# Compressing the paged key and value cache: 32 by 32 transposes on VectorE and a product on four row groups

## The edit

The pages are transposed by VectorE, in blocks of 32 by 32, from SBUF to SBUF: one instruction takes, for keys or values, one half of the features of every head (chunk c = 2 * kv + half), all 16 pages, 2048 elements per partition. Each block holds 32 rows, which is two segments. A block leaves the rows of a page in the partition group of 32 where they were, so the product runs on four row groups of 32 partitions: for each chunk and row of a segment four matmuls with 32 contraction rows and 128 weight columns, into four PSUM banks, and 128 moving columns in decode, 32 in the prompt. The weights are laid out for it twice as large (every 32 partitions hold a copy); those of the values take the place of the mLSTM output, which goes to device memory and comes back behind the last request. The transposes on TensorE and the copies out of PSUM are gone. GpSimd fetches the key parts and the value parts of 16 pages apart. The bias takes four row groups too.

```diff
-            for odd in range(2):
-                for kv in range(2):
-                    for half in range(2):
-                        sp.dma_start(s.w1[AD * odd:AD * (odd + 1), kv, :, half, :],
-                                     a["cmp_w1"][0, kv, STRIDE * half:STRIDE * (half + 1)].rearrange("s d e -> d s e")).then_inc(s.small_in, 16)
+            sp.dma_start(s.hmt_scratch, s.carry[:, 0:KT * TOK]).then_inc(s.hmt_moved, 16)
+
+            def load_w1(kv):
+                for row in range(0, P, QUAD):
+                    for dh in range(2):
+                        for half in range(2):
+                            sp.dma_start(s.w1[kv][row:row + QUAD, :, dh, AD * half:AD * (half + 1)],
+                                         a["cmp_w1"][0, kv, STRIDE * half:STRIDE * (half + 1), QUAD * dh:QUAD * (dh + 1)]
+                                         .rearrange("s d e -> d s e")).then_inc(s.small_in, 16)
+
+            load_w1(0)
...
             for c in range(2, 5):
                 ring.load(sp, c % 2, matrix(w_in, O_AQ + 512 * c), after=(tm_done, TILES * (c - 1)))
+                if c == 2:
+                    sp.wait_ge(s.hmt_moved, 16)
+                    load_w1(1)
...
+                    for row in range(0, P, QUAD):
+                        half, dh, at = n // 8, n // 4 % 2, 4 * (n % 4) + row // QUAD
+                        r = slice(row, row + QUAD)
+                        last = pe.matmul(s.ps[0:AD, 1 + 2 * (row // QUAD), kv:kv + 1], s.w1[kv][r, at, dh, AD * half:AD * (half + 1)],
+                                         peT[r, dh, kv, half, at:at + 1], start=n == 0, stop=n == STRIDE - 1)
...
-    def tensor_turn(self, pe, source, t, u, q):
...
-        for pg in range(4):
-            last = pe.transpose(self.bank(v)[:, P * pg:P * (pg + 1)],
-                                source(first + pg)[:, 256 * kv + P * gp:256 * kv + P * (gp + 1)], self.s.ident[:])
-        last.then_inc(self.turned, 1)
...
+    def vector_turn(self, dve, t, c):
+
+        dve.wait_ge(self.used, t * 4 + (c + 1))
+        x = self.source.rearrange("p n (v g h d) -> p n v g h d", v=2, g=G, h=2)[:, :, c // 2, :, c % 2, :]
+        out = self.xt[:, c % 2].rearrange("p s (g n y) -> p n g y s", g=G, y=2)
+        dve.transpose(out, x.rearrange("p n g (y s) -> p n g y s", y=2)).then_inc(self.turned, 1)
+
+    def tensor_mix(self, pe, t, c, piece, pieces):
+
+        s, kv, dh = self.s, c // 2, c % 2
         if piece == 0:
...
+            pe.wait_ge(self.turned, t * 4 + (c + 1))
         per = STRIDE // pieces
         for at in range(per * piece, per * (piece + 1)):
-            for o in range(2):
-                out = s.ps[:, o, 2 * n * kv:2 * n * (kv + 1)].rearrange("e (p n) -> e p n", p=2)
-                last = pe.matmul(out[:, :, self.wide * h:self.wide * (h + 1)],
-                                 s.w1[AD * o:AD * (o + 1), kv, at].rearrange("p a e -> p (a e)"),
-                                 self.xt[AD * o:AD * (o + 1), u % 2, at], start=at == 0, stop=at == STRIDE - 1)
+            for q in range(4):
+                r = slice(QUAD * q, QUAD * (q + 1))
+                last = pe.matmul(s.ps[:, q, self.wide * kv:self.wide * (kv + 1)], s.w1[kv][r, at, dh, :], self.xt[r, c % 2, at, :],
+                                 start=dh == 0 and at == 0, stop=dh == 1 and at == STRIDE - 1)
...
-    def scalar_move(self, act, t, u, q):
-        self.move(act, act.copy, self.moved, t, u, q)
-
-    def vector_move(self, dve, t, u, q):
-        self.move(dve, dve.tensor_copy, self.moved_odd, t, u, q)
...
+            sp.wait_ge(comp.used, 4 * NB + 2)
+            sp.dma_start(s.carry[:, 0:KT * TOK], s.hmt_scratch).then_inc(s.hmt_moved, 16)
+            sp.wait_ge(s.hmt_moved, 32)
...
             with pool.Fori(0, NB - 1) as i:
-                for h in range(2):
-                    pool.wait_ge(comp.turned, i * comp.turns + comp.turns // 2 * (h + 1))
-                    load_pages(pool, s, i + 1, h, later_in[h])
+                numbers = page_numbers(pool, s, i + 1)
+                for kv in range(2):
+                    pool.wait_ge(comp.turned, i * 4 + 2 * (kv + 1))
+                    load_pages(pool, s, numbers, kv, later_in[kv])
...
                 dve.tensor_reduce(nmax[:, 0:1], s.ps[0:QR, 5, 0:NCMP], X, ALU.max, negate=True).then_inc(c_max, 1)
-                move_pages(0, 1)
+                turn_pages(0)
                 dve.wait_ge(c_exp, b + 1)
...
-                move_pages(0, 3)
+                turn_pages(1)
...
-                move_pages(1, 3)
+                turn_pages(2)
                 scale(2, sw, w_exp, w_scaled)
 
                 add_mask(0)
-                move_pages(2, 1)
                 add_mask(1)
                 add_mask(2)
-                move_pages(2, 3)
+                turn_pages(3)
```

More of the change, by code:

```diff
@@ L48 @@
 DFF = 2816
+QUAD = 32
 FT = DFF // P
@@ L1390, in block_attention_turn @@
         sem = lambda name: s.semaphore(name)
-        peT = sb("position_columns", [P, 2, 2, STRIDE])
+        peT = sb("position_columns", [P, 2, 2, 2, STRIDE])
         moved_pe, turned_pe, turned, freed, summed = [sem(n) for n in (
@@ L1405, in _ @@
         def _(pe):
-            pe.wait_ge(s.small_in, 16 * 10)
-            for odd in range(2):
-                last = pe.matmul(s.ps[AD * odd:AD * (odd + 1), 0, 0:AD], s.pe_rows[:], s.ident[0:AD, 0:AD], start=True, stop=True)
+            pe.wait_ge(s.small_in, 16 * 34)
+            for row in range(0, P, QUAD):
+                for dh in range(2):
+                    last = pe.matmul(s.ps[row:row + QUAD, 0, AD * dh:AD * (dh + 1)], s.pe_rows[:, QUAD * dh:QUAD * (dh + 1)],
+                                     s.ident[0:AD, 0:AD], start=True, stop=True)
             last.then_inc(turned_pe, 1)
@@ L1423, in _ @@
                 last.then_inc(turned, 1)
-            pe.wait_ge(freed, 10)
+            pe.wait_ge(freed, 12)
             for kv in range(2):
                 for n in range(STRIDE):
[L1427 to L1431, removed]
+                    for row in range(0, P, QUAD):
+                        half, dh, at = n // 8, n // 4 % 2, 4 * (n % 4) + row // QUAD
+                        r = slice(row, row + QUAD)
+                        last = pe.matmul(s.ps[0:AD, 1 + 2 * (row // QUAD), kv:kv + 1], s.w1[kv][r, at, dh, AD * half:AD * (half + 1)],
+                                         peT[r, dh, kv, half, at:at + 1], start=n == 0, stop=n == STRIDE - 1)
             last.then_inc(summed, 1)
@@ L1436, in _ @@
             dve.wait_ge(turned_pe, 1)
-            dve.tensor_copy(peT[:], s.ps[:, 0, 0:AD].rearrange("d (x h n) -> d x h n", x=2, h=2)).then_inc(moved_pe, 1)
+            dve.tensor_copy(peT[:], s.ps[:, 0, 0:P].rearrange("d (y x h n) -> d y x h n", y=2, x=2, h=2)).then_inc(moved_pe, 1)
             dve.wait_ge(summed, 1)
             dve.tensor_copy(s.pe_bias[:], s.ps[0:AD, 1, 0:2]).then_inc(moved_pe, 1)
-            dve.wait_ge(moved_pe, 2)
-            dve.tensor_tensor(s.pe_bias[:], s.pe_bias[:], s.ps[0:AD, 3, 0:2], ALU.add)
+            for n in range(1, 4):
+                dve.wait_ge(moved_pe, n + 1)
+                dve.tensor_tensor(s.pe_bias[:], s.pe_bias[:], s.ps[0:AD, 1 + 2 * n, 0:2], ALU.add).then_inc(moved_pe, 1)
         @block.scalar
@@ L1456, with __init__ @@
 class Compress:
-    def __init__(self, nc, s, ctx, name, pages, batch, banks):
+    def __init__(self, nc, s, ctx, name, pages, source):
         sb = lambda n, shape: ctx.enter_context(nc.sbuf_tensor(f"{name}_{n}", shape, F32))
[L1461 to L1467, removed]
+        self.s, self.source, self.n, self.wide = s, source, pages * P // STRIDE, 2 * pages * G
+        self.xt = sb("segments_turned", [P, 2, STRIDE, self.wide])
+        self.second = sb("second_half", [AD, 2, G * self.n + 4])
+        self.hid = sb("hidden", [AD, 2, G, self.n])
+        self.turned, self.used, self.shifted, self.added, self.gelu, self.out = [
@@ L1468, in __init__ @@
             s.semaphore(f"{name}_{n}") for n in (
-                "x_turned", "x_moved", "x_odd_moved", "x_used", "second_ready", "hidden_in_ready", "hidden_ready", "compressed")]
+                "x_turned", "x_used", "second_ready", "hidden_in_ready", "hidden_ready", "compressed")]
     def sums(self, kv, part):
[L1473 to L1477, removed]
@@ L1490, in tensor_mix, with natural @@
-    def tensor_mix(self, pe, t, u, piece, pieces):
-        s, n = self.s, self.n
-        h, kv = u // 2, u % 2
+        out = self.s.ps[AD * part:AD * (part + 1), 0:4, self.wide * kv:self.wide * (kv + 1)]
+        return out.rearrange("e a (x y) -> e a x y", y=2)
+    def natural(self, ap):
+        return ap.rearrange("e (x a y) -> e a x y", a=4, y=2)
+    def vector_turn(self, dve, t, c):
[3 more added lines that the diff above has]
+        dve.transpose(out, x.rearrange("p n g (y s) -> p n g y s", y=2)).then_inc(self.turned, 1)
@@ L1505, in tensor_mix, with tensor_first @@
         if piece == pieces - 1:
```

(93 more changed lines are left out.)

26 lines of the change are left out of this document (removed).

## The program it belongs to

```python
def compress(kv, w1, pe, w2):        # kv (B,S,2,G,d), G = 4 heads, d = 64
    nseg = S // CMP_STRIDE           # segments of 16 rows
    seg = kv[:, :nseg * CMP_STRIDE].reshape(B, nseg, CMP_STRIDE, 2, A_KV_HEADS, A_HEAD_DIM)
    first = jnp.einsum('bnskgd,ksde->bnkge', seg[:, :-1], w1[:, :CMP_STRIDE])
    second = jnp.einsum('bnskgd,ksde->bnkge', seg[:, 1:], w1[:, CMP_STRIDE:])
    pe_bias = jnp.einsum('ksd,ksde->ke', pe, w1)
    hid = jax.nn.gelu(first + second + pe_bias[:, None, :])
    return jnp.einsum('bnkge,kef->bnkgf', hid, w2)
```

## The kernel as it stood

| | |
|---|---|
| time, median of 3 runs | 2140.15 us (2138.55 to 2145.47) |
| profiled execution, span | 2137.2 us |
| TensorE matmul busy | 1976.7 us (92%) |
| TensorE weight load busy | 1434.7 us (67%) |
| VectorE busy | 800.2 us (37%) |
| ScalarE busy | 658.6 us (31%) |
| GpSimd busy | 104.1 us (5%) |
| moved by DMA | 229.67 MB, mean 107 GB/s |
| mean granted TensorE clock | 0.948 |

### Its profile

One profiled execution on the slowest core, in us unless ns is written; L12 is line 12 of the kernel. 1 busy time (PEld: TensorE's weight loads), 2 busy tenths in 40 slices (PEclk: granted clock), 3 DMA queues, 4 the chain that ended last, 5 costly groups with the idle time before them and its releaser, 6 DMA issues. The chain is left out here.

```text
span 2137.2 us, 35746 instructions
## 1 busy us (share of the span) xinstructions
PE 1976.7 (92%) x13231; PEld 1434.7 (67%) x13231; DVE 800.2 (37%) x1869; ACT 658.6 (31%) x1448; POOL 104.1 (5%) x250
## 2 busy tenths in 40 slices
PE   5999978898999899999999999699999699998998
PEld 3776435444345655566777777599987599997776
DVE  2000225454111166753444444411114545445344
ACT  2111000132000376753443443311114345455232
POOL 0000000000000000002111110000000011110000
PEclk8999999999999599999999999699999799999999
DMA  7444110474611120005656663222223032323221
GB/s 284 170 159 157 40 41 16 129 235 179 185 60 42 25 63 2 2 31 188 193 186 189 199 196 122 81 72 80 80 78 121 21 99 79 98 79 94 87 74 65
DMA packets 189411, 229.67 MB, mean 107 GB/s; under 512 B 21639, under 2 KB 142412, under 8 KB 189011
## 3 DMA queue, kind: packets, MB, share of 16 engines
q1 hardware_dynamic: 180350, 198.92, 28.8%
q0 software_dynamic: 8960, 29.37, 4.4%
HBM read 212.72 MB, written 23.85 MB: 111 GB/s over the span
## 5 line engine op out<-in xcount | busy, mean ns | idle before, releaser
L218 PE MATMUL ps<-h_high,up_split_weights 128*128 128x272 f32 x1408 | 235.9, 290 | 7.1 <-DVE h_low L206 7.1
L218 PEld LDWEIGHTS ps<-h_high,up_split_weights 128*128 128x128 f32 x1408 | 199.7, 190 | 7.2 <-issue 7.2
L256 PE MATMUL ps<-weights,h_fm 128*128 128x512 f32 (+1 forms) x400 | 173.3, 594 | 1.9 <-DVEq L1334 1.9
L2404 PE MATMUL ps<-ffn_out_split_weights,ffn_out_split_lhs 128*128 128x512 f32 (+1 forms) x660 | 156.7, 398 | 9.2 <-DVE ffn_out_split_lhs L2466 9.2
L1502 PE MATMUL ps<-dc_segments_fm,cmp_w_sb 64*128 64x128 f32 x2048 | 147.1, 283 | 0.2 <-DVE dc_segments_fm L1541 0.2
L2404 PEld LDWEIGHTS ps<-ffn_out_split_weights,ffn_out_split_lhs 128*128 128x128 f32 (+1 forms) x660 | 114.5, 175 | 48.4 <-DVE ffn_out_split_weights L178 9.4
L218 PE MATMUL ps<-h_low,up_split_weights 128*128 128x272 f32 x704 | 145.9, 289 | 0.0
L256 PEld LDWEIGHTS ps<-weights,h_fm 128*128 128x128 f32 (+1 forms) x400 | 68.8, 174 | 105.6 <-issue 105.6
L1502 PEld LDWEIGHTS ps<-dc_segments_fm,cmp_w_sb 64*128 64x128 f32 x2048 | 124.7, 187 | 21.1 <-issue 21.1
L617 PE MATMUL ps<-h_fm,weights 128*128 128x272 f32 x512 | 123.7, 401 | 1.7 <-ACTq L672 1.7
L1622 POOL DMA_DIRECT2D weights<-in_cache_cmp_kv x112 | 60.2, 537 | 1219.9 <-issue 1219.9
(11 more groups left out here) (451 smaller groups left out, 3016.5 us busy)
## 6 DMA issues: line engine op xcount, KB each, us to landing
slc_pages<-in_cache_slc_kv SPq DMA_DIRECT2D x256, 128.0 KB, 2.2
weights<-in_cache_cmp_kv POOLq DMA_DIRECT2D x112, 256.0 KB, 3.7
weights<-in_w_in SPq DMA_DIRECT2D x13, 2048.0 KB, 7.9
weights<-in_w_up SPq DMA_DIRECT2D x44, 512.0 KB, 4.9
ada_rest_weights<-in_w_ada SPq DMA_DIRECT2D x16, 1024.0 KB, 7.4
mlstm_fm_then_residual<-in_state_C SPq DMA_DIRECT2D x8, 1024.0 KB, 6.2
out_s_C<-c_new SPq DMA_DIRECT2D x8, 1024.0 KB, 8.6
win_rows<-in_cache_win_kv SPq DMA_DIRECT2D x16, 512.0 KB, 3.6
```

The lines of the kernel that those rows point to most:

```text
L218: last = pe.matmul(out(half), a[:, k, c0:c0 + P], b[:, k, half * HALF:(half + 1) * HALF], start=k == 0 and n == 0, stop=k == KT - 1 and n ...
L256: last = pe.matmul(ps[0:rows(t), (at + t) % 5, 0:width], lhs[:, k, cols(t)], w[:, k, c0:c0 + width], start=k == 0, stop=k == ktiles - 1)
L2404: last = pe.matmul(s.ps[0:rows(t), t, :], x[:, k, cols(t)], w[:, k, :], start=k0 + k == 0 and term == 0, stop=k0 + k == ktiles - 1 and ter ...
```

## Timing with the edit

The kernel now needs 2.6% more time.

The changed kernel takes 2196.69 us (median of 4 runs, 2192.93 to 2198.63) where the kernel before takes 2141.06 us (4 runs, 2138.55 to 2145.47): ratio 1.0255, 95% interval 1.024 to 1.027. It is 55.6 us slower. The profiled execution spans 2194.6 us, 57.4 more than that of before.

The account below looks back on a forecast made before the run. The prediction took TensorE's queue to bound the kernel where the change acts; its terms (+49, +19, +7, +7, +7) summed to +89 us, taken as +75, for 2215 us, range 2165 to 2260, with 0.82 for slower.

Parts of the forecast that it names:

- two row groups did not load side by side, so I expect four not to: Decode product: 512 records at 58 ns, 30 us against 15, less 8 for removed transposes: +7 us a pass.
- Removing 64 transposes: Decode loop, TensorE: 64 page transposes at about 120 ns each go away, 8 us less a pass.
- The forecast's rival: Product: weight loads of four 32-row groups overlap, about 29 ns a record, kernel near 2095 us; chance of faster 0.13.
- up to 2.8 us: Each VectorE transpose of 2048 elements, priced from 0.69 us per 512, takes up to 2.8 us.
- +1 us a pass: Decode loop: VectorE transposes ahead of the softmax chain that TensorE awaits add an estimated 1 us a pass, 7 in all.
- VectorE's busy share: Decode stage before the change: VectorE busy 22 of 50 us, while TensorE is busy 48.2.
- The prompt's compression, +19 us: Prompt's compression: 11 us for 16 transposes and 128 records becomes 30 us for 512 records at 58 ns.
- The position sums, +7 forecast: Position sums: from 128 to 256 records at 57 ns, 7 us more.
- The first request, +7 forecast: First request: 7 us more, counted apart from the seven passes of the loop.
- Fetching keys and values apart: Page fetches: they have a whole pass and stay hidden, adding nothing.
- The loop, +56 forecast with its VectorE term: Loop over requests, seven passes: +49 us for TensorE's work and +7 for VectorE's transposes.
- The sum of +75: Whole kernel: terms sum to +89 us, taken as +75 because some added records will fill waits.

## Looking back

### Why the prediction came near with the wrong cause

The main cause of the measured slowdown is VectorE, not TensorE's product: the four transposes of a pass take 14.8 us of VectorE's program order, stand ahead of the softmax steps that TensorE waits for, and behind the longest of these waits (3.25 us in a pass) the clock that TensorE is granted falls to 0.50. With the transposes cut to an eighth and everything else as changed the kernel took 2127.8 us instead of 2196.7, a pass of the loop 45.7 instead of 54.9 us, and was faster than the kernel before by 0.7%. With half of the product's records left out a pass took 54.8 us, as much as with all. The forecast had put the loss on the product; that its sum came near is luck.

**The step that failed: "two row groups did not load side by side, so I expect four not to", hence 58 ns for each of 512 records.** At full clock a record of the four groups costs 29 ns (128 records in 3.75 us). The 58 ns of two groups and the 29 of four are the same 116 ns per group, so two groups should have been side by side already, and a row of the kernel before, which I hadn't used, shows it: 8 records of the second layer, all on one group of 64 rows and with 127 weight columns, take 1.10 us at granted clock 1.00; with the last one's latency of 0.28 us taken off that is some 0.1 us each, about twice the 58 ns.

```profile
1184.13 1.10 PE L1529 MATMUL ps<-cmp_w_sb,dc_hidden 64*127 64x64 f32 x8
```

So a record of 64 rows doesn't cost 58 ns for having half the rows; it does when two groups overlap. One rate measured with one number of groups cannot tell serial loads of 55 ns from paired loads of twice that. The section "Key Properties" of the Trainium skill's page "TensorEngine Tiling (Array Packing)" says that different tiles can load weights and multiply in parallel; the 29 ns agree. So the product costs 512 x 29 = 15 us a pass at full clock, what it cost before, and not 30 (as it ran, tails and low clock included, it was busy 20.4 us a pass against 18.5). Removing 64 transposes does relieve TensorE: in the kernel whose VectorE transposes are cut to an eighth it is busy 41.5 us a pass, where it was 48.1 before (336.11/348 of 49.8). The forecast's rival, four groups that load side by side and a product that stays at 15 us, was right about TensorE, and its 2095 us was still far off, since it has nothing for what VectorE's transposes do to the waits.

**The transposes' price and place, "up to 2.8 us" and "+1 us a pass".** This was the term to enlarge. A transpose takes 3.70 us; written densely it takes 2.31, and the kernel then takes 2162.1 us. The dense price, 1.13 ns an element, is no higher than the rate of the copies I used (0.69 us for 512 elements, 1.35 ns); the write with 512 bytes from element to element is what they don't show. The section "Measured stream behaviour on trn2" of the Trainium skill's page "Vector Engine (DVE) Microarchitecture Reference" gives 1.71 ns an element for an output that hops 4 KiB at every element, and 1.05 where all is contiguous, both for another operation. The trace comes near both: 3.70 us for 2048 elements are 1.81 ns each, the dense 2.31 us are 1.13, each with the instruction's fixed part. Writing densely alone takes 34.6 us off, so the price is a large part. The place counts too: I had looked at VectorE's busy share, 22 of 50 us, but what counts is which steps stand behind the new work in its order. Cutting only the transpose ahead of the compressed softmax's division and the one ahead of the last mask took 45.4 us off, of the 69 that cutting all four takes off.

**What a wait costs when the clock falls with it.** A pass grew by 5.1 us. TensorE's work shrank by 6.6 us (48.1 to 41.5, at clocks of 0.98 and 0.94), its idle time grew by 6.5 us (from 1.7 to 8.2), and the same work took 5.2 us longer at a granted clock of 0.83 (46.7 against 41.5): -6.6 + 6.5 + 5.2 = +5.1. By this account of TensorE's time almost half of what was added in the loop is the clock and not the wait itself. Not all of it need lie on the path. In the passes compared 3.1 us do: from the scaled probabilities to the second layer, where TensorE has no gap, the same instructions took 12.25 us behind the long wait and 9.13 with all four transposes cut. The sum had no such term.

**The prompt's compression, +19 us, measured +17.7, again for another reason.** The forecast had 512 records at 58 ns; they took 54, but at granted clock 0.50 for 27 us on end. With each record moving 128 columns instead of 32 the clock came to 1.00, a record to 29 ns, and the kernel to 2183.1 us; 11.3 of the 17.7 us came back. The rest no run takes apart; an estimate from the same price: 512 records at 29 ns are 15 us, where 16 transposes and 128 records had taken 11. Sixteen full transposes put ahead of the same product did not raise it (2198.9 us).

**The smaller terms.** The position sums, +7 forecast, cost nothing: 256 records in the 7 us that 128 took. The first request, +7 forecast, gave 5.5 us back. The prompt's attention, unchanged in code, took some 5 us longer than before, most of it within the scatter of its traces (216.3 to 221.6 us in the runs). Fetching keys and values apart costs nothing that shows: the loop's waits name no page fetch. The loop, +56 forecast with its VectorE term, measured +35.9. The sum of +75 came near +55.6 by luck: two wrong halves partly made up for each other. Over the loop TensorE's work was put at +49 us and fell by some 46, and VectorE was put at +7, where longer waits (mostly for VectorE) and slower work came to some +82.

**What stays open.** Why the clock is at 0.50 at the start of every pass: this spell begins ahead of the first transpose, and with the first and the fourth transpose cut six of seven passes still have it. What the second and the third transpose cost by themselves: no run cut them alone. How much of the pass the longer waits for ScalarE's copies of the keys cost: they are 11.7 of some 46 us of added idle time in the loop, and grow to 26.5 us in all with small transposes, so the removed transposes had filled waits as well; but no run puts other work in their place. And why the clock rose in the prompt's product before and stays low now with 32 moving columns.

### What to carry to other kernels

When work moves to an engine that is half idle, go through its program order and ask which waiting step each new instruction stands in front of, and price it in its own layout: a transpose with strided writes cost 3.70 us here where a dense one cost 2.31. A record's cost with two row groups says nothing about four until one knows whether it is per group or per queue; a row with one group, in the same trace, would have told. A wait put into a stage that ran at full clock can cost more than its length: in this loop 6.5 us of idle time a pass came with 5.2 us of slower work.

### What the runs showed of the hardware

- Four row groups of 32 with 128 weight columns run at 29 ns a record at granted clock 1.00 (1.2 GHz: 54 to 59 ns), half of what two groups of 64 cost (58 ns at 1.00); one group of 64 took 1.10 us for 8 records; with one moving column and 64 weight columns 28 ns at 0.50, where two groups took 55.
- TensorE can be busy without a gap and stay at 1.2 GHz: 27 us of four-group product with 32 moving columns, also behind 16 full transposes. With 128 moving columns the same product was granted 2.4 GHz 3.6 us after its start.
- VectorE turns 2048 float32 elements per partition in blocks of 32 by 32 in 2.31 us when it writes densely and in 3.70 with a stride of 512 bytes.
